# Four gather sections instead of three in each routing round of a PEER layer

**Profile.** The page is one execution under the profiler, slowest core; times in us unless marked ns, Lnnn a source line. Parts: engine busy times, 40 slices in busy tenths (PEclk is TensorE's granted clock), DMA queues, the critical chain, the costliest instruction groups (busy, mean ns, idle before and its releaser), DMA issues. The chain is left out here.

```text
span 3105.7 us, 36276 instructions
## 1 busy us (share of the span) xinstructions
PE 2494.0 (80%) x10823; PEld 1488.2 (48%) x10823; DVE 2298.1 (74%) x5560; ACT 616.1 (20%) x1137; POOL 1826.9 (59%) x1831
## 2 busy tenths in 40 slices
PE   6778987584666656456529999999999999999994
PEld 1545654383454434234315555555555555555552
DVE  0488998359889989899927677677667667776766
ACT  1212221212122222234311111111111111111113
POOL 0447767006666757676737666666656666666661
PEclk9889998797788778678759999999999999999997
DMA  9510003128898989899999999999999999999993
GB/s 333 210 55 0 0 0 149 61 55 295 337 349 296 367 293 361 306 382 413 385 367 367 376 400 410 374 410 368 410 371 411 409 370 410 370 410 367 410 409 146
DMA packets 286727, 948.47 MB, mean 305 GB/s; under 512 B 29742, under 2 KB 67170, under 8 KB 283033
## 3 DMA queue, kind: packets, MB, share of 16 engines
q0 software_dynamic: 184320, 671.17, 55.7%
q1 hardware_dynamic: 102296, 275.94, 23.3%
HBM read 904.25 MB, written 42.75 MB: 305 GB/s over the span
## 5 line engine op out<-in xcount | busy, mean ns | idle before, releaser
L926 POOL DMA_INDIRECT slots<-in_expert_v,wanted x640 | 797.3, 1246 | 329.5 <-issue 175.0
L926 POOL DMA_INDIRECT slots<-in_expert_u,wanted x640 | 693.2, 1083 | 488.7 <-issue 186.2
L934 DVE CUSTOM_DVE_ANT_0 slots<-slots,h 128x1024 f32<-128x1024 f32 x640 | 749.3, 1223 | 68.8 <-DMA slots<-in_expert_u,wanted 50.0
L1892 PE MATMUL s_dense_ps<-early,uT 128*128 128x384 f32 x2048 | 683.3, 487 | 0.0
L1901 PE MATMUL y_dense_ps<-early,coef_dense 128*128 128x512 f32 x1536 | 680.6, 592 | 1.5 <-DVE coef_dense L1956 1.5
L969 DVE SCALAR_TENSOR_TENSOR y_all<-slots,coef_d,y_all 128x1024 f32<-128x1024 f32 x384 | 495.3, 1290 | 29.9 <-DVE coef_dense L1956 13.3
L1892 PEld LDWEIGHTS s_dense_ps<-early,uT 128*128 128x128 f32 x2048 | 380.1, 191 | 238.7 <-issue 2.0
L1901 PEld LDWEIGHTS y_dense_ps<-early,coef_dense 128*128 128x128 f32 x1536 | 281.9, 190 | 308.9 <-issue 306.1
L1078 PE MATMUL y_ps<-slots,diag 128*32 128x512 f32 x1024 | 167.0, 789 | 186.0 <-DMA slots<-in_expert_v,wanted 158.9
L1850 ACT COPY uT<-uT_ps 128x512 f32<-128x512 f32 x256 | 149.3, 583 | 674.4 <-PE uT_ps L1884 674.4
L1956 DVE TENSOR_TENSOR coef_dense<-act_sb,g_tile 128x384 f32<-128x384 f32 x128 | 73.8, 577 | 248.1 <-ACT act_sb L1860 248.1
(11 more groups left out here) (205 smaller groups left out, 2236.2 us busy)
## 6 DMA issues: line engine op xcount, KB each, us to landing
early<-in_expert_u SPq DMA_DIRECT2D x128, 512.0 KB, 8.8
early<-in_expert_v SPq DMA_DIRECT2D x128, 512.0 KB, 7.0
g_tile<-table_scratch SPq DMA_DIRECT2D x64, 384.0 KB, 9.8
w_out_sb<-in_w_ada SPq DMA_DIRECT2D x8, 2048.0 KB, 9.1
table_scratch<-early SPq DMA_DIRECT2D x2, 6144.0 KB, 19.6
table_scratch<-part SPq DMA_DIRECT2D x2, 6144.0 KB, 20.5
slots<-in_expert_u,wanted POOLq DMA_INDIRECT x640, 9.4
slots<-in_expert_v,wanted POOLq DMA_INDIRECT x640, 9.5
```

The costliest lines, as they stand in the source:

```text
L926: pool.indirect_dma_start(self.slots[:, j, :], None, table, bass.IndirectOffsetOnAxis(ap=self.wanted[:, p, j:j + 1], axis=0)).then_inc(sel ...
L934: dve.tensor_tensor_reduce(out=slot, in0=slot, in1=h, scale=1.0, scalar=0.0, op0=ALU.mult, op1=ALU.add, accum_out=dots[:, j:j + 1]).then_i ...
L1892: ins = pe.matmul(s_ps[:, :], uT[:, s % 2, t, :], hT[:, t, :], start=(t == 0), stop=(t == DT - 1))
```

**Old kernel.**

- median of three runs: 3111.89 us
- profiled execution, its own time: 3107.41 us
- its span in the trace: 3105.7 us
- VectorE (DVE) busy: 2298.1 us, 74%
- TensorE (PE) busy: 2494.0 us, 80%
- GpSimd (POOL) busy: 1826.9 us, 59%
- gathers of `expert_u` and of `expert_v`: 640 each, 671.17 MB together
- mean rate of all DMA: 305 GB/s

**Task.**

```python
def peer_ffn(h, w_q, sub_keys, expert_u, expert_v):
    q = (hf @ w_q).reshape(T, PEER_HEADS, 2, D_HALF)
    s = jnp.einsum('thid,hind->thin', q, sub_keys)
    sv, si = lax.top_k(s, TOPK)
    cand = (sv[:, :, 0, :, None] + sv[:, :, 1, None, :]).reshape(T, PEER_HEADS, TOPK * TOPK)
    cidx = (si[:, :, 0, :, None] * N_KEYS + si[:, :, 1, None, :]).reshape(T, PEER_HEADS, TOPK * TOPK)
    top_s, pos = lax.top_k(cand, TOPK)
    eidx = jnp.take_along_axis(cidx, pos, axis=-1)
    gates = jax.nn.softmax(top_s.astype(jnp.float32), axis=-1).astype(h.dtype)
    ...
    u = expert_u[eb]
    act = jax.nn.gelu(jnp.einsum('thkd,td->thk', u, hb)) * gb
    return jnp.einsum('thk,thkd->td', act, expert_v[eb])
```

**Modification.**

`PER_ROUND` goes from 3 to 4, so the seven rounds do 28 sections (14 heads) and the table stage keeps two heads. A round's sections are placed anew between the steps of the choice of experts, and `decode(b, 0)` moves behind the second `weigh`. The table stage makes 14 quads ahead of the first of its heads, then 50 behind the dots of head 14 and 32 behind those of head 15. How a one-hot row is made is unchanged. The lines that carry this:

```diff
@@ -55,7 +55,7 @@
 NDENSE = 3
 NGATHER = NB - NDENSE - 2
 CARRIED = 2 * HEADS
-PER_ROUND = 3
+PER_ROUND = 4
 IN_ROUTING = PER_ROUND * (NB - 1)
 NCHUNK = 4
 CHUNK = NDENSE * P // NCHUNK
@@ -1162,7 +1162,7 @@
         block = ctx.enter_context(nc.Block())
         x1_v = x1_dram.rearrange("(b p) d -> b p d", p=P)
 
-        SWITCH = 2 * HEADS // PER_ROUND + 1
+        SWITCH = 2 * HEADS // PER_ROUND
         y_at = 2 * HEADS
 
         def sections(b):
@@ -1212,11 +1212,11 @@
                 store(b)
                 if b < NB - 1:
                     reload(b + 1)
-                if b == SWITCH:
+                if b == SWITCH + 1:
                     sp.wait_ge(ga.ring.u_used, HEADS * TOPK)
                     ga.load_h(sp, h_dram[1])
-            sp.wait_ge(y_copied, 1)
-            sp.dma_start(y_dram, y_sb).then_inc(y_stored, 16)
+                    sp.wait_ge(y_copied, 1)
+                    sp.dma_start(y_dram, y_sb).then_inc(y_stored, 16)
             sp.wait_ge(y_stored, 16)
             sp.wait_ge(h_stored, 16 * NB)
             sp.wait_ge(hT_stored, 16 * NB)
@@ -1228,10 +1228,6 @@
                 ga.stage(pool, n, n % 2)
                 ga.ring.issue(pool, ga.ring.u, n, n % 2)
                 ga.ring.issue(pool, ga.ring.v, n, n % 2)
-            n = IN_ROUTING // 2
-            ga.stage(pool, n, n % 2)
-            ga.ring.issue(pool, ga.ring.u, n, n % 2)
-            ga.ring.issue(pool, ga.ring.v, n, n % 2, slots_of(2 * n))
 
         @block.scalar
         def _(act):
@@ -1273,25 +1269,27 @@
                     ga.diagonal(act, s // 2, j)
 
             def round(b, more=True):
-                s0, s1, s2 = sections(b)
+                s0, s1, s2, s3 = sections(b)
                 if s0 > 0:
                     diagonals(s0 - 1)
                 gelu(s0)
                 query(b, 1)
                 if more:
                     norm(b + 1)
+                if s0 == y_at:
+                    act.wait_ge(ga.ring.slot_free, (HEADS + 1) * TOPK)
+                    act.copy(y_sb, y_ps[:, :, :].rearrange("p a n -> p (a n)")).then_inc(y_copied, 1)
                 diagonals(s0)
+                gelu(s1)
                 spread_out(b, 0)
-                gelu(s1)
                 if more:
                     turned(b + 1)
                 diagonals(s1)
-                if s1 == y_at:
-                    act.wait_ge(ga.ring.slot_free, (HEADS + 1) * TOPK)
-                    act.copy(y_sb, y_ps[:, :, :].rearrange("p a n -> p (a n)")).then_inc(y_copied, 1)
+                gelu(s2)
                 if more:
                     query(b + 1, 0)
-                gelu(s2)
+                diagonals(s2)
+                gelu(s3)
                 spread_out(b, 1)
                 softmax(b)
 
@@ -1336,15 +1334,17 @@
                     ga.combine(pe, s // 2, k, y_ps)
 
             def round(b, more=True):
-                s0, s1, s2 = sections(b)
+                s0, s1, s2, s3 = sections(b)
                 if s0 > 0:
                     combine(s0 - 1)
                 query(b, 1)
                 combine(s0)
                 if more:
                     turn(b + 1)
+                combine(s1)
+                if more:
                     query(b + 1, 0)
-                combine(s1)
+                combine(s2)
 
             pe.sem_inc(ga.ring.slot_free, TOPK)
             pe.wait_ge(w_q_loaded, 16 * DT // 2)
@@ -1461,8 +1461,6 @@
                 dve.tensor_tensor(best[:, :, :], best[:, :, :], over_heads, ALU.subtract).then_inc(less_max, 1)
                 if section is not None:
                     ga.weigh(dve, section // 2, section % 2)
-                    if y_at in sections(b):
-                        dve.wait_ge(y_stored, 16)
                 decode(b, NG - 1)
                 dve.wait_ge(exp_done, b + 1)
                 cq.did(dve.tensor_reduce(gate_sum[:, :], best[:, :, :], AX.X, ALU.add))
@@ -1501,21 +1499,25 @@
             ga.fold_ident(dve, ident)
 
             def round(b, more=True):
-                s0, s1, s2 = sections(b)
+                s0, s1, s2, s3 = sections(b)
                 cq.round(False)
                 dots(s0)
                 choose_keys(b, 0)
                 weigh(s0)
+                dots(s1)
                 choose_pairs(b, 0)
-                dots(s1)
                 if more:
                     modulate(b + 1)
+                weigh(s1)
+                if s0 == y_at:
+                    dve.wait_ge(y_stored, 16)
                 decode(b, 0)
-                weigh(s1)
+                dots(s2)
                 choose_keys(b, 1)
-                dots(s2)
+                weigh(s2)
+                dots(s3)
                 choose_pairs(b, 1)
-                gate(b, s2)
+                gate(b, s3)
 
             for b in range(1, NB):
                 round(b, more=(b < NB - 1))
@@ -1579,11 +1581,11 @@
         QUAD = 4
         NQ = CHUNK // QUAD
         FIRST = IN_ROUTING // 2
-        QUADS = (12, 20, 20, 20, 18, 6)
+        QUADS_AHEAD = 14
+        QUADS = (50, 32)
         COMBINE_AFTER = (3, 6, 9, 12)
-        COMBINE_LAST = (3, 5, 5, 5)
         WEIGH_AFTER = 1
-        assert sum(QUADS) == NCHUNK * NQ and IN_ROUTING % 2 == 1
+        assert QUADS_AHEAD + sum(QUADS) == NCHUNK * NQ and IN_ROUTING % 2 == 0
         OH = 8
         both = sb("halves_and_y", [P, 2, 2 * NDENSE * PAIRS])
         halves = both[:, 0, :].rearrange("p (i d k) -> p i d k", i=2, d=NDENSE)
@@ -1627,8 +1629,7 @@
         def _(pool):
             pool.iota(keys_i[:, :], pattern=[[1, NK]], base=0, channel_multiplier=0).then_inc(keys_iota, 1)
             ring = ga.ring
-            ring.issue(pool, ring.v, FIRST, FIRST % 2, range(ga.width, TOPK))
-            for n in range(FIRST + 1, CARRIED):
+            for n in range(FIRST, CARRIED):
                 ga.stage(pool, n, n % 2)
                 ring.issue(pool, ring.u, n, n % 2)
                 ring.issue(pool, ring.v, n, n % 2)
@@ -1654,24 +1655,21 @@
                 to = part[c % 2][:, :, k * QUAD:(k + 1) * QUAD].rearrange("p a t -> p t a")
                 act.copy(to, table_ps[w % 2][:, :, :]).then_inc(quad_taken, 1)
 
+            for j in range(TOPK // 2, TOPK):
+                ga.diagonal(act, FIRST - 1, j)
+            for q in range(QUADS_AHEAD):
+                take_quad(q)
             for n in range(FIRST, CARRIED):
-                if n > FIRST:
-                    ga.gelu(act, n, 0)
+                ga.gelu(act, n, 0)
                 for j in range(TOPK // 2):
                     ga.diagonal(act, n, j)
                 ga.gelu(act, n, 1)
                 for q in range(QUADS[n - FIRST]):
-                    take_quad(sum(QUADS[:n - FIRST]) + q)
-                    if n == FIRST and q == WEIGH_AFTER:
-                        for j in range(TOPK // 2, TOPK):
-                            ga.diagonal(act, n, j)
-                    if FIRST < n < CARRIED - 1 and q - 1 in COMBINE_AFTER[0:2]:
+                    take_quad(QUADS_AHEAD + sum(QUADS[:n - FIRST]) + q)
+                    if q - 1 in COMBINE_AFTER[0:2]:
                         k = 2 + COMBINE_AFTER.index(q - 1)
                         for j in range(4 * k, 4 * k + 4):
                             ga.diagonal(act, n, j)
-                if n == CARRIED - 1:
-                    for j in range(TOPK // 2, TOPK):
-                        ga.diagonal(act, n, j)
 
         @block.tensor
         def _(pe):
@@ -1693,17 +1691,17 @@
                     pe.matmul(table_ps[w % 2][:, q, :], hot2[:, t % OH, :], hot1[:, t % OH, :], start=True, stop=True
                               ).then_inc(hot_used, 1)
 
-            for k in range(2):
-                ga.combine(pe, FIRST, k, y_ps)
+            for q in range(2):
+                quad(q)
+            for k in range(2, 4):
+                ga.combine(pe, FIRST - 1, k, y_ps)
+            for q in range(2, QUADS_AHEAD):
+                quad(q)
             for n in range(FIRST, CARRIED):
                 for q in range(QUADS[n - FIRST]):
-                    quad(sum(QUADS[:n - FIRST]) + q)
-                    if n == FIRST and q in COMBINE_AFTER[0:2]:
-                        ga.combine(pe, n, 2 + COMBINE_AFTER.index(q), y_ps)
-                    if n > FIRST:
-                        for k in range(4):
-                            if q == (COMBINE_LAST if n == CARRIED - 1 else COMBINE_AFTER)[k]:
-                                ga.combine(pe, n, k, y_ps)
+                    quad(QUADS_AHEAD + sum(QUADS[:n - FIRST]) + q)
+                    if q in COMBINE_AFTER:
+                        ga.combine(pe, n, COMBINE_AFTER.index(q), y_ps)
 
         @block.vector
         def _(dve):
@@ -1723,16 +1721,18 @@
                 dve.tensor_scalar(hot2[:, t % OH, :], keys[:, :], by_pair[:, 1, t:t + 1], None,
                                   ALU.is_equal).then_inc(hot_ready, 1)
 
+            dve.wait_ge(keys_ready, 1)
+            dve.wait_ge(by_pair_ready, NDENSE)
+            for w in range(QUADS_AHEAD):
```

(11 more changed lines are left out.)

**Outcome.** Run time stayed within half a per cent, down by 0.14%.

The changed kernel takes 3108.15 us (median of 20 runs, 3102.26 to 3110.59) against 3111.72 us for the kernel before (20 runs): ratio 0.9986, 95% interval 0.998 to 0.9993. It is faster, by 3.6 us, a little over a quarter of the 13 us forecast. The profiled execution took 3104.47 us, its span is 3102.8 us (before: 3107.41 and 3105.7).

A forecast was written before the change was run, and what follows sets the result against it. VectorE was taken to pace both the routing and table stages. The terms +64 +12 -64 -31 +6 summed to -13 us, giving 3099 us, range 3074 to 3126.

The forecast's parts named there:

- 56 dots into the rounds: Routing rounds: seven more sections are 56 dots, one every 1.15 us, adding 64 us.
- other waits of VectorE in the rounds: Routing: some 14 us more waiting for u gathers, 2 us a round, less about 2 us of other waits: +12 us.
- 56 dots out of the table stage: Table stage: the dots moved into routing take 64 us from it.
- start of the stage: Table stage's start: 6 us charged, as no dots cover the making of the pair columns any more.
- from the last one-hot to the dense stage: Table stage's end: 54 us of tail become about 22, a gain near 31 us; only the last part's store stays.
- Dots moved from stage to stage cancel: VectorE paces both stages, so 64 us added to routing and 64 us taken from the table stage gain nothing.
- the last v gathers, the combine and the next u issues fit: Table stage's end: these fit in about 58 us, while 32 quads follow the last dots.
- its worst case: Routing held by the DMA near 352 GB/s: a round takes 105 us rather than 85, the kernel ends near 3160 us.
- The 2 us of other waits in the rounds that were to vanish: Routing rounds: about 2 us of VectorE's waits other than for u gathers vanish, taken off the 14 us.

**Why the prediction was right in its direction and wrong in its size.**

The forecast was 13 us faster; 3.6 us were measured. **The main cause of the small gain is that new waits of VectorE ate what the table stage had won. One-hots stood 24.8 us longer behind TensorE, which waited for the last head's late v gathers, and VectorE waited 19.7 us longer in the rounds, where GpSimd could not issue the gathers faster.** Against these 44.5 us stand 34 us won at the end of the table stage and 10.6 us of other waits saved in it.

| term | forecast | the traces |
|---|---|---|
| 56 dots into the rounds | +64 | +64 (1.15 us each) |
| other waits of VectorE in the rounds | +12 | +19.7 (u gathers 42.6 to 62.5, spread 12.8 to 12.6) |
| 56 dots out of the table stage | -64 | -64 |
| start of the stage | +6 | -3.2 (9.2 before; 2.6 and 3.4 after) |
| waits for u gathers in the stage | not named | -7.4 |
| one-hots waiting for TensorE | not named | +24.8 (0.3 to 25.1) |
| from the last one-hot to the dense stage | -31 | -34 (53.9 to 19.8) |

The right column adds up to 0; the spans differ by -2.9, so about 3 us remain unassigned. That the kernel came out faster at all is in part luck: the 7.4 us of waits for u gathers and the 9.2 us between the charge for the stage's start and what it measured were not forecast, and without them the change would by this sum have cost some 13 us instead of winning 3.6.

- **Dots moved from stage to stage cancel: right.** The rounds end 84.3 us later, 64 for the dots and 20 for waits.
- **The end of the stage: its size was right (31 forecast, 34 measured), but the step that failed stands here: "the last v gathers, the combine and the next u issues fit" into the 58 us of one-hots behind the last dots, so that no wait was charged there.** The one-hots' waits for TensorE measured 24.8 us more than before. TensorE was to combine the last head after 3, 6, 9 and 12 quads, its v gathers were not there, and the quads behind it stood still for 24 us. Behind this lay GpSimd: the first v issue of that head took 17.85 us instead of the usual 0.94, while VectorE ran 16 dots without a break. So late, the last of the 16 v gathers met a store of a table part, and landed 22 us after its issue. With VectorE made to pause once, for 0.15 us, at that issue, it took 1.15 us, the last v gather landed 6 us after its issue, the waits for TensorE fell to 1.3 us, and the kernel took 3095.9 us (ratio to the kernel before 0.9949, 0.9932 to 0.9966, where the change has 0.9986). With the last head moved up, 26 and 56 quads behind the two heads instead of 50 and 32, and its combines later, it took 3088.0 us (0.993, 0.9911 to 0.9949). Putting only the combines later removed the wait for TensorE but lengthened the wait for the last store from 18.6 to 33.9 us, and showed no gain in time.
- **That gathers had to leave the stage for its end to shorten: implied by the sum, and borne out by one run.** The kernel before with only its last head put earlier in the order of the quads took 3105.4 us (ratio 0.9994, 0.9985 to 1.0004), no gain that the runs can show: the DMA engines were full to the end of the stage, and what its end won went into 15 us more of waits for u gathers.
- **The cost in the rounds was under-sized, 12 us for 20, and read from the wrong resource.** The forecast looked at the DMA share of 0.95, and its worst case held the rounds to 352 GB/s; the second round ran at 389 GB/s. With half rows for the v gathers of the rounds, a quarter of the bytes less, the DMA share of a late round fell from 0.98 to 0.81, but VectorE still waited 65.2 us for u gathers. With the v gathers of every fourth slot left out, an eighth fewer issues, it waited 33.7 us, and the rounds ended 32.8 us earlier. GpSimd's issue is the limit: 74.3 us busy and 19 us of gaps in a round of 96 us. The 100 us for which GpSimd waited in the rounds before were the room there was, and they were in the trace; the 112 more gathers, at 1.11 us and a gap of 0.30 us each, need an estimated 158 us.
- **The 2 us of other waits in the rounds that were to vanish stayed** (those for the spread columns went from 12.8 to 12.6 us), and the stage's start, charged 6 us, became 3 us shorter: the making of the pair columns cost 3.4 us, but 6.6 us of waiting for the key numbers, which GpSimd makes, fell away.

**What to carry to other kernels.**

When transfers are moved into another stage, count the engine that issues them as a resource of its own: its busy time plus the gap between two issues, against the length of the stage, and look at whether it waits for work now. An engine that works in order hands each late arrival on to everything behind it. To put the late work further back moves the wait; it is won only when what made the arrival late goes too.

**What the runs showed of the hardware.**

One indirect gather's issue on GpSimd, 0.94 us in the median of the v gathers, took 1.99 us beside VectorE's dots in many places: in the changed kernel's trace 185 issues took 1.9 to 2.1 us, and 183 of them lay mostly beside a dot. In three of the six traces of the changed kernel and its variants the last head's first v gather took far longer, 17.85, 12.60 and 12.60 us, followed by a second long one (7.16 us beside one-hots, and twice 4.65 us, begun beside the last dots). Each time VectorE was at work without a break. In the runs with a pause of VectorE, with the last head moved up, and with fewer issues the first v gather took 1.14 to 1.15 us. The last of these had no pause and the same 60.6 us of waiting ahead of it, so an unbroken VectorE does not always bring the long issue on. What starts it stays open. That a short pause avoids it rests on one trace and on four measured times, all below the twenty of the changed kernel.

The Trainium skill, page "SBUF — State Buffer", section "Who interferes with whom", says that VectorE and GpSimd share one pair of ports under an exclusive lock, that a VectorE instruction with two inputs in SBUF contends with a GpSimd instruction that reads SBUF, and that a VectorE instruction in a 2-port mode, if it issues first, blocks GpSimd for its whole length. The dot has two inputs in SBUF, and the gather reads its row numbers there. The issues of 1.99 us fit a lock of one instruction: they are 1.05 us longer than the usual 0.94 us, and the dots start every 1.15 us. The 17.85 us go over some fifteen instructions of VectorE, which is more than one instruction's lock would give.

Halving the row that an indirect gather reads (4 KB to 2 KB) did not speed its issue: with half rows for the v gathers, the issues of the rounds took 1.13 us on average, against 1.11 with whole rows.
